# The head and the first two head pairs of a decoder kernel in another order, with a place of its own for the first query weights

## The chip, the cores and the metric

The kernel runs on one Trainium2 chip, on all 8 of its NeuronCores at once. Each core has a tensor engine (PE, whose sequence of weight loads is shown as PEld), a vector engine (DVE), a scalar engine (ACT), GpSimd (POOL) and a sync engine (SP), which here only issues DMAs. The metric is the device time in microseconds of the slowest core. Cores 0 to 3 are one die, 4 to 7 the other.

## What is computed

The reference is a trunk of `DEPTH = 2` layers over 1024 tokens of width 1024, in float32. Layer 0 mixes tokens with forgetting attention, layer 1 with a causal pooling over windows of 2, 4, 8 and 16 tokens; each is followed by an MLP with squared ReLU.

```python
def fox_attention(h, w_qkv, w_f, b_f, w_o):
    q, k, v = jnp.split(h @ w_qkv, 3, axis=-1)          # 16 heads of 64
    log_f = jax.nn.log_sigmoid((h @ w_f + b_f).astype(jnp.float32))
    cum = jnp.cumsum(log_f, axis=1)
    ...
    logits = jnp.einsum('bqhd,bkhd->bhqk', q_i, k) * scale
    logits = logits + (c_i.transpose(0, 2, 1)[..., :, None] - cum_t[..., None, :])
    p = jax.nn.softmax(jnp.where(mask, logits, NEG_INF), axis=-1)
    ...
for i in range(DEPTH):
    h = h + mixers[i % N_MIXERS](rmsnorm(h, norm_mix[i]))
    h = h + sq_relu_mlp(rmsnorm(h, norm_mlp[i]), mlp_w1[i], mlp_w2[i])
return rmsnorm(h, final_norm)
```

## The kernel before, in words

**Tiling.** Each core finishes 128 tokens (and 16 ahead of them, for the pooling windows: 144 query columns) and computes keys and values for all 1024 for itself, so the cores exchange nothing. Every float32 operand is split into a rounded part and a remainder (`_hi`, `_lo`), and each product is three passes of PE: hi by hi, lo by hi and hi by lo. ACT makes the hi part of a weight tile (a copy, L506), DVE the lo part (a subtraction, L789).

**Weights** come as 160 *units* of 512 KB in the order of `unit_order()`. In the stretch of this case they are: unit 0, the keys of head pair 0; unit 1, its queries; unit 2, the queries of pair 1; unit 3, the keys of pair 1; units 4 and 5, queries and keys of pair 2; units 6 and 7, those of pair 3. Up to the output projection they go through a ring of four places (`ring_a`). SP issues the loads in this order, each after a wait: units 1 to 3 for the end of the first values (`proj_full` at 8, which frees the memory of their raw weights), unit u from 4 on for the last use of unit u - 4. `split_until(n)` on ACT and on DVE splits the units below n that aren't split yet; the unit must have landed.

**The head.** PE multiplies the first value weights tile by tile of tokens (in the order `V0_ORDER`), then sums the squares of x (L1316, placed behind the tile that `STAT_BEHIND` names), the keys and queries of pair 0, the gates. Meanwhile DVE and ACT work out the norm's scale, the parts of v, the gate sums, and the parts of k and q. x itself arrives in `x_stage`, eight pieces of 4 KB in each partition; ACT and DVE split it and square it.

**The pairs.** For pair p, PE runs `scores(p)`: eight tiles of 128 keys, and between them the first half of the keys of pair p+1. The scores go round four banks of PSUM, so tile t + 4 waits until ACT has read tile t (`s_used`, two counts a tile: L598, with the decay as bias). Behind scores(p) come the sums of pair p - 1, the queries of p+1, the second half of the keys of p+1 and the product of probabilities and values of pair p - 1. On the other engines pair p needs a chain: ACT copies the logits; DVE takes their maximum over tiles (L929, three steps), POOL over partitions (L463); DVE subtracts it (L934); ACT takes the exponential (L618) in two halves; DVE sums (L948); ACT and DVE split the probabilities (L623, L953). Between them stand the parts of k and q of pair p+1: ACT makes the upper half and the rounded part of q (L534, L540), DVE adds, scales and subtracts (L821, L825, L829).

The order on every engine is written out by hand, with semaphores between engines; nothing is scheduled by a program. ACT's table of functions is loaded by instructions that are put in ahead of the first function that the present table lacks: exponential and logarithm in the gates (L576, L578), exponential again ahead of the first L618.

## Time and profile before

| | |
|---|---|
| three runs | 536.12, 537.3 and 598.43 us; median 537.3 us |
| the profiled execution | 537.99 us; span of its slowest core 536.2 us (core 0), of the others 532.7 to 536.0 us |
| PE, PEld busy | 512.7 us (96%), 475.0 us (89%) |
| DVE, ACT, POOL busy | 397.2 us (74%), 358.9 us (67%), 23.5 us (4%) |
| chain that ended last | PE 76%, DVE 15%, ACT 4%, DMA 2%, issue 2% |
| DMA | 92.11 MB, mean 172 GB/s |

The span runs from the first instruction to the last of a core; the time of a run is some 1.8 us more. "Idle before" is the time for which the engine stood still ahead of an instruction, with the engine or DMA that ended it. PEclk is the clock that PE was granted, as a share of the full 2.4 GHz; 0.50 is 1.2 GHz. Ends of matmuls are modelled: a matmul's shown end lies some 0.16 us behind the start of its successor, so starts tell more than ends.

### The profile page before, as it was taken

To read this page: it belongs to the slowest core of one execution; us is meant where nothing else is said; L and a number is where in the kernel's file an instruction comes from. 1 tells how busy PE (TensorE), PEld (TensorE's weight loads), DVE (VectorE), ACT (ScalarE), POOL (GpSimd) and SP (SyncE) were. 2 spreads that over 40 slices of the span, in tenths; PEclk is the share of its full clock that TensorE was granted. 3 is DMA by queue.
4 is the path that set the end of the run, shared out by engine and by line. 5 is a ranking of instruction groups with operands and counts; after the bars stand their busy time and mean duration, and the time that the engine had idled before them with its cause. 6 is when DMAs were issued, how large, how long until landed. Compare 5 with 4: busy or idle time off the path is not lost.

```text
span 536.2 us, 8481 instructions; the slowest of 8 cores (532.7 to 536.2 us)
## 1 busy us (share of the span) xinstructions
PE 512.7 (96%) x3400; PEld 475.0 (89%) x3400; DVE 397.2 (74%) x542; ACT 358.9 (67%) x609; POOL 23.5 (4%) x33
## 2 busy tenths in 40 slices
PE   4998979999999999999999999999999999999994
PEld 4997858999998999889999999999999878888883
DVE  2975385886178842887869799996777869798883
ACT  6936675952558436569446879893654669898761
POOL 1000101000000000000000050000000000000000
PEclk9999988999999999999999999999999989999998
DMA  8802411120221102213069999979878299999951
GB/s 204 286 23 97 157 45 40 39 79 1 80 78 40 41 0 79 79 40 118 2 184 314 344 356 294 289 219 314 261 266 275 81 304 286 325 339 339 313 198 39
DMA packets 27430, 92.11 MB, mean 172 GB/s; under 512 B 3584, under 2 KB 5120, under 8 KB 27392
## 3 DMA queue, kind: packets, MB, share of 16 engines
q1 hardware_dynamic: 27104, 91.42, 52.6%
q8 instruction: 27, 0.44, 0.4%
q10 hardware_dynamic: 288, 0.16, 0.1%
q14 instruction: 11, 0.09, 0.1%
HBM read 91.04 MB, written 0.52 MB: 171 GB/s over the span
## 4 chain that ended last, share of the span: by engine, by line
PE 76%; DVE 15%; ACT 4%; DMA 2%; issue 2%; SPq 0%; DVEq 0%; ACTq 0%
PE acc L1281 10%; DVE w_lob L789 8%; PE acc L1199 4%; PE acc L1200 4%; PE acc L1201 4%; PE acc L1181 4%; PE acc L1180 4%; PE acc L1179 4%; PE acc L1284 4%; PE acc L1483 3%; PE acc L1484 3%; PE acc L1485 3%; PE acc L1518 3%; PE acc L1516 3%; PE acc L1517 3%
## 5 line engine op out<-in xcount | busy, mean ns | idle before, releaser
L789 DVE TENSOR_TENSOR w_lob<-w_rawb,w_hib 128x1024 fp32r<-128x1024 f32 x138 | 164.1, 1231 | 11.7 <-ACT w_hib L506 11.2
L506 ACT ACTIVATE w_hib<-w_rawb 128x1024 fp32r<-128x1024 f32 x138 | 137.8, 1048 | 4.8 <-DMA w_rawb<-in_weights 4.7
L1281 PE MATMUL acc<-h_parts,w_hib 128*128 128x288 f32 x256 | 62.9, 336 | 0.8 <-DVE act_sb L1026 0.8
L1281 PE MATMUL acc<-hidden_parts,w_hib 128*128 128x288 f32 x256 | 63.0, 340 | 0.0
L1284 PE MATMUL acc<-hidden_parts,w_lob 128*128 128x144 f32 x256 | 58.0, 232 | 0.0
L598 ACT ACTIVATE logit<-acc,neg_decay_cols,key_scale 128x144 f32<-128x144 f32 x128 | 50.2, 485 | 10.4 <-PE acc L1256 4.6
L1284 PE MATMUL acc<-h_parts,w_lob 128*128 128x144 f32 x256 | 55.1, 235 | 0.6 <-DVE h_parts L1012 0.6
L1179 PE MATMUL acc<-w_hia,x_gain_parts 128*128 128x256 f32 x192 | 54.5, 284 | 0.0
L1181 PE MATMUL acc<-w_loa,x_gain_parts 128*128 128x256 f32 x192 | 54.3, 283 | 0.0
L1180 PE MATMUL acc<-w_hia,x_gain_parts 128*128 128x256 f32 x192 | 54.3, 283 | 0.0
L1199 PE MATMUL acc<-x_gain_parts,w_hia 128*128 128x512 f32 x128 | 50.9, 397 | 1.7 <-DVE w_loa L789 1.1
L1200 PE MATMUL acc<-x_gain_parts,w_hia 128*128 128x512 f32 x128 | 50.8, 397 | 0.0
L1201 PE MATMUL acc<-x_gain_parts,w_loa 128*128 128x512 f32 x128 | 50.5, 395 | 0.0
L1284 PEld LDWEIGHTS acc<-hidden_parts,w_lob 128*128 128x128 f32 x256 | 48.5, 191 | 0.2 <-DVE hidden_parts L1017 0.2
L1281 PEld LDWEIGHTS acc<-hidden_parts,w_hib 128*128 128x128 f32 x256 | 47.9, 189 | 0.0
L1284 PEld LDWEIGHTS acc<-h_parts,w_lob 128*128 128x128 f32 x256 | 47.0, 190 | 0.8 <-DVE h_parts L1012 0.8
L1281 PEld LDWEIGHTS acc<-h_parts,w_hib 128*128 128x128 f32 x256 | 46.1, 189 | 1.0 <-issue 1.0
L521 ACT ACTIVATE v_hi<-acc,rstd_col 128x256 fp32r<-128x256 f32 x32 | 14.3, 473 | 36.7 <-PE acc L1181 35.1
L1180 PEld LDWEIGHTS acc<-w_hia,x_gain_parts 128*128 128x128 f32 x192 | 36.8, 192 | 0.1
L1179 PEld LDWEIGHTS acc<-w_hia,x_gain_parts 128*128 128x128 f32 x192 | 36.8, 192 | 0.1
L1181 PEld LDWEIGHTS acc<-w_loa,x_gain_parts 128*128 128x128 f32 x192 | 36.8, 192 | 0.0
L929 DVE TENSOR_TENSOR max_tmp<-logit 128x1152 f32<-128x1152 f32 x8 | 10.9, 1358 | 33.5 <-ACT logit L598 33.5
(205 smaller groups left out, 1209.0 us busy)
## 6 DMA issues: line engine op xcount, KB each, us to landing
w_rawb<-in_weights SPq DMA_DIRECT2D x138, 512.0 KB, 8.1
w_rawa<-in_weights SPq DMA_DIRECT2D x22, 512.0 KB, 3.4
x_stage<-in_x_t SPq DMA_DIRECT2D x7, 512.0 KB, 10.9
w_vg_raw<-in_w_vg SPq DMA_DIRECT2D x7, 136.0 KB, 10.5
residual<-in_x_own SPq DMA_DIRECT2D x1, 576.0 KB, 4.6
gain_row<-in_gain_out SPq DMA_DIRECT2D x1, 512.0 KB, 9.1
out<-y_nat SPq DMA_DIRECT2D x2, 256.0 KB, 2.4
mask_f<-in_mask SPq DMA_DIRECT2D x1, 288.0 KB, 12.3
```

The source lines that it names most:

```text
L506: act.activation(hi[:, :], raw[:, :], ACT.Copy).then_inc(w_hi, 1)
L598: act.activation(lg[:, t * Q2 + half * QN:t * Q2 + (half + 1) * QN], ps[:, c0:c0 + QN], ACT.Identity, bias=ncol[:, t * HEADS + 2 * p + hal ...
L789: dve.tensor_tensor(lo[:, :], raw[:, :], hi[:, :].bitcast(F32), ALU.subtract).then_inc(w_lo, 1)
L1179: pe.matmul(dst, xg_hi_t(k, t * P, P), hi[:, c], start=(k == 0), stop=False)
L1180: pe.matmul(dst, xg_lo_t(k, t * P, P), hi[:, c], start=False, stop=False)
L1181: mm = pe.matmul(dst, xg_hi_t(k, t * P, P), lo[:, c], start=False, stop=(k == KD - 1))
L1199: pe.matmul(bank(proj_bank(n)), hi[:, w], xg_hi_t(k, c * HALF, HALF), start=(k == 0), stop=False)
L1200: pe.matmul(bank(proj_bank(n)), hi[:, w], xg_lo_t(k, c * HALF, HALF), start=False, stop=False)
L1201: mm = pe.matmul(bank(proj_bank(n)), lo[:, w], xg_hi_t(k, c * HALF, HALF), start=False, stop=(k == KD - 1))
L1281: wide = lambda: pe.matmul(dst[:, 0:Q2], hi[:, w], src[:, k * Q2:(k + 1) * Q2], start=first, stop=last)
L1284: mm = pe.matmul(dst[:, 0:QN], lo[:, w], src[:, k * Q2:k * Q2 + QN], start=False, stop=False)
L1483: pe.matmul(bank(c % 4), x_hi, hi[:, w], start=(k == 0), stop=False)
```

## The change

Five things are changed.

1. The squares of x are summed behind the first tile of the last value step (`STAT_BEHIND` 1 to 0).
2. Unit 1 has a place of its own at `LP + 18432`, where pieces 4 to 6 of x lay. SP loads it when seven squares and nine split pieces of x are done, no longer at the end of the values. ACT splits it ahead of the root, DVE after four of the eight v parts.
3. The own tokens (`xr`) are loaded behind units 4 and 5, no longer ahead of them.
4. ACT and DVE have head, pair 0 and pair 1 in another order, written out; `q_parts` is cut in two on both engines. From pair 2 on the order is the old one.
5. A one-element exponential behind the q half of pair 1 brings the table load forward to there.

The program of PE is the same but for the place of the sums of squares; POOL's is the same.

```diff
-STAT_BEHIND = 1
+STAT_BEHIND = 0
...
+        slot_q0 = ring_slot("q0", LP + 18432)
+
         def slot_of(u):
 
+            if u == 1:
+                return slot_q0
             return ring_a[(u + RING_A - 1) % RING_A] if u < FIRST_B else ring_b[(u - FIRST_B) % RING_B]
...
+                    elif u == 1:
+
+                        sp.wait_ge(sq_done, KD - 1)
+                        sp.wait_ge(xg_lo, FIRST_PIECES + KD - 2)
                     elif u:
 
                         sp.wait_ge(proj_full, NT)
...
             for u in range(1, RING_A):
                 load_unit(u)
-            sp.wait_ge(ncol_done, 1)
-            sp.dma_start(xr[:, :], x_own).then_inc(xr_s, 16)
-            for u in range(4, len(UNITS)):
+            for u in range(RING_A, len(UNITS)):
                 load_unit(u)
+                if u == RING_A + 1:
+
+                    sp.wait_ge(ncol_done, 1)
+                    sp.dma_start(xr[:, :], x_own).then_inc(xr_s, 16)
...
+            split_until(2)
             root(0, NT, tok_stat[:, 0:NT], tok_stat[:, NT:2 * NT])
             for t in V0_ORDER:
                 v_part(0, t)
-            split_until(2)
...
             k_part(0, 0)
-            q_parts(0)
+            split_until(3)
+            q_halves(0)
             split_until(4)
+            q_high(0)
             k_part(0, 1)
...
+            act.wait_ge(ncol_done, 1)
+            for t in range(4):
+                logits(0, t)
+            split_until(5)
+            for t in range(4, 6):
+                logits(0, t)
+            split_until(6)
+            for t in range(6, NT):
+                logits(0, t)
+            k_part(1, 0)
+            q_halves(1)
+            act.activation(fin[:, 6:7], ones[:, 0:1], ACT.Exp).then_inc(consts_ready, 1)
+            q_high(1)
+            split_until(7)
+            k_part(1, 1)
+            probs(0, 0)
+            probs(0, 1)
+            for t in range(2):
+                logits(1, t)
+            prob_part(0, 0)
+            for t in range(2, NT):
+                logits(1, t)
+            split_until(8)
+            k_part(2, 0)
+            pack_sums(0)
+            q_halves(2)
+            prob_part(0, 1)
+            q_high(2)
...
+            split_until(6)
+            maximum(0)
+            k_part(1, 0)
+            q_scaled(1)
+            q_low(1)
+            shifted(0, 0)
+            shifted(0, 1)
+            k_part(1, 1)
+            sums(0)
+            prob_part(0, 0)
+            split_until(7)
+            maximum(1)
+            split_until(8)
+            k_part(2, 0)
+            q_scaled(2)
+            prob_part(0, 1)
+            q_low(2)
```

Three places show it, as lists of the instructions of one engine in program order (a number behind a tile's name is its buffer; `x2` is two in a row).

**DVE, from the gate input to the decay columns.** `w_loa` and `w_loq` are lo parts of weight units: before 147 is unit 1, 150 unit 2, 153 unit 3; now `w_loq_207` is unit 1 and stands one row above this piece, between the v parts. Before:

```order
L789 TENSOR_TENSOR w_loa_147<-w_rawa_146,w_hia_148 128x1024
L816 TENSOR_TENSOR k_lo<-acc,k_hi 128x512
L821 TENSOR_TENSOR q_f_113<-acc,q_half 128x144
L825 TENSOR_TENSOR q_f_113<-q_f_113,rstd_row 128x144
L829 TENSOR_TENSOR q_lo_104<-q_f_113,q_hi_102 64x144 x2
L886 TENSOR_TENSOR gate_l<-gate_l,key_cols 128x128
L888 TENSOR_TENSOR gate_a<-gate_a,gate_l 128x128
L894 TENSOR_TENSOR gate_earlier<-gate_earlier,gate_a 128x16 x7
L789 TENSOR_TENSOR w_loa_150<-w_rawa_149,w_hia_151 128x1024
L789 TENSOR_TENSOR w_loa_153<-w_rawa_152,w_hia_154 128x1024
L816 TENSOR_TENSOR k_lo<-acc,k_hi 128x512
L899 TENSOR_TENSOR neg_decay_cols<-key_cols,acc 128x128
```

Now:

```order
L930 SCALAR_TENSOR_TENSOR gate_a<-gate_z,key_cols 128x128
L932 TENSOR_TENSOR gate_l<-gate_l,key_cols 128x128
L934 TENSOR_TENSOR gate_a<-gate_a,gate_l 128x128
L860 TENSOR_TENSOR k_lo<-acc,k_hi 128x512
L833 TENSOR_TENSOR w_loa_150<-w_rawa_149,w_hia_151 128x1024
L865 TENSOR_TENSOR q_f_113<-acc,q_half 128x144
L869 TENSOR_TENSOR q_f_113<-q_f_113,rstd_row 128x144
L943 TENSOR_TENSOR gate_earlier<-gate_earlier,gate_a 128x16 x7
L875 TENSOR_TENSOR q_lo_104<-q_f_113,q_hi_102 64x144 x2
L833 TENSOR_TENSOR w_loa_153<-w_rawa_152,w_hia_154 128x1024
L948 TENSOR_TENSOR neg_decay_cols<-key_cols,acc 128x128
L860 TENSOR_TENSOR k_lo<-acc,k_hi 128x512
```

Unit 2 went ahead of the q parts, the gate sums stand between the halves of the q work, and the decay columns now come ahead of the second k part.

**DVE, from the maximum of pair 0 to the subtraction.** Before:

```order
L929 TENSOR_TENSOR max_tmp_99<-max_tmp_99 128x288
L789 TENSOR_TENSOR w_loa_156<-w_rawa_155,w_hia_157 128x1024
L789 TENSOR_TENSOR w_loa_147<-w_rawa_146,w_hia_148 128x1024
L816 TENSOR_TENSOR k_lo<-acc,k_hi 128x512
L821 TENSOR_TENSOR q_f_113<-acc,q_half 128x144
L825 TENSOR_TENSOR q_f_113<-q_f_113,rstd_row 128x144
L829 TENSOR_TENSOR q_lo_105<-q_f_113,q_hi_103 64x144 x2
L816 TENSOR_TENSOR k_lo<-acc,k_hi 128x512
L934 TENSOR_TENSOR logit_93<-logit_93,max_all 128x1152 x2
```

Now:

```order
L833 TENSOR_TENSOR w_loa_156<-w_rawa_155,w_hia_157 128x1024
L833 TENSOR_TENSOR w_loa_147<-w_rawa_146,w_hia_148 128x1024
L978 TENSOR_TENSOR max_tmp_99<-logit_93 128x1152
L978 TENSOR_TENSOR max_tmp_99<-max_tmp_99 128x576
L978 TENSOR_TENSOR max_tmp_99<-max_tmp_99 128x288
L860 TENSOR_TENSOR k_lo<-acc,k_hi 128x512
L865 TENSOR_TENSOR q_f_113<-acc,q_half 128x144
L869 TENSOR_TENSOR q_f_113<-q_f_113,rstd_row 128x144
L875 TENSOR_TENSOR q_lo_105<-q_f_113,q_hi_103 64x144 x2
L983 TENSOR_TENSOR logit_93<-logit_93,max_all 128x1152 x2
```

The two units (156 and 147: 4 and 5) are split ahead of the maximum, and the second k part has gone behind the subtraction.

**ACT, pairs 0 and 1.** Before:

```order
L534 ACTIVATE q_half<-acc 128x144
L540 ACTIVATE q_hi_103<-q_f_113 64x144 x2
L527 ACTIVATE k_hi<-acc 128x512
L618 ACT_TABLE_LOAD
L618 ACTIVATE logit_93<-logit_93 128x1152 x2
L623 ACTIVATE p_hi_97<-logit_93 128x1152 x2
L598 ACTIVATE logit_94<-acc,neg_decay_cols,key_scale 128x144 x16
L506 ACTIVATE w_hia_151<-w_rawa_149 128x1024
```

Now:

```order
L544 ACTIVATE q_half<-acc 128x144
L644 ACT_TABLE_LOAD
L644 ACTIVATE final_stats<-ones 128x1
L552 ACTIVATE q_hi_103<-q_f_113 64x144 x2
L516 ACTIVATE w_hia_151<-w_rawa_149 128x1024
L537 ACTIVATE k_hi<-acc 128x512
L625 ACTIVATE logit_93<-logit_93 128x1152 x2
L605 ACTIVATE logit_94<-acc,neg_decay_cols,key_scale 128x144 x4
L630 ACTIVATE p_hi_97<-logit_93 128x1152
L605 ACTIVATE logit_94<-acc,neg_decay_cols,key_scale 128x144 x12
L516 ACTIVATE w_hia_154<-w_rawa_152 128x1024
```

The table load stands ahead of the q parts, four of sixteen logits of pair 1 ahead of the first half of the probabilities, twelve behind it; the second half follows further down, behind unit 7 (154) and the q half of pair 2. The second k part of pair 1 now has unit 6 (151) ahead of it.

## Rows read from the trace of the kernel before

**Rows 1.** The longest late wait on PE, whole run: us in total, times, longest.

```profile
PE acc L1251 <- ACT logit L598: 3.0, 1, 3.0
```

**Rows 2.** Timeline of PE: start us, us, engine line, tile, [idle before it].

```profile
37.34 0.50 PE L1199 MATMUL acc<-x_gain_parts,w_hia 128*128 128x512 f32 x1 [0.56 <-DVE v_lo L810]
44.15 0.38 PE L1218 MATMUL acc<-x_gain_parts,w_hia 128*128 128x288 f32 x1 [0.65 <-DVE w_loa L789]
70.45 0.40 PE L1251 MATMUL acc<-q_hi,k_hi 128*128 128x288 f32 x1 [0.43 <-DVE q_lo L829]
74.46 0.39 PE L1200 MATMUL acc<-x_gain_parts,w_hia 128*128 128x512 f32 x1
74.68 0.39 PE L1201 MATMUL acc<-x_gain_parts,w_loa 128*128 128x512 f32 x1
78.11 0.58 PE L1251 MATMUL acc<-q_hi,k_hi 128*128 128x288 f32 x1 [3.04 <-ACT logit L598]
79.39 0.63 PE L1200 MATMUL acc<-x_gain_parts,w_hia 128*128 128x512 f32 x1
79.82 0.63 PE L1201 MATMUL acc<-x_gain_parts,w_loa 128*128 128x512 f32 x1
```

**Rows 3.** Timeline of the SP queue: the loads of units 1 to 3.

```profile
36.82 1.29 SPq L420 DMA_DIRECT2D w_rawa<-in_weights  x3
```

**Rows 4.** Timeline of ACT, head and pairs 0 and 1.

```profile
34.69 0.21 ACT L511 ACTIVATE token_stats<-token_stats 128x8 f32<-128x8 f32 x1 [6.31 <-DVE token_stats L795]
41.69 1.06 ACT L506 ACTIVATE w_hia<-w_rawa 128x1024 fp32r<-128x1024 f32 x1 [2.21 <-DMA w_rawa<-in_weights]
42.96 1.28 ACT L576 ACT_TABLE_LOAD   x1
72.70 2.44 ACT L618 ACTIVATE logit<-logit 128x1152 f32<-128x1152 f32 x2 [0.72 <-DVE logit L934]
75.05 2.20 ACT L623 ACTIVATE p_hi<-logit 128x1152 fp32r<-128x1152 f32 x2
77.15 3.72 ACT L598 ACTIVATE logit<-acc,neg_decay_cols,key_scale 128x144 f32<-128x144 f32 x10
```

**Rows 5.** Timeline of DVE, the same stretch.

```profile
24.16 1.28 DVE L840 SCALAR_TENSOR_TENSOR x_gain_parts<-x_stage,gains,x_gain_parts 128x1024 fp32r<-128x1024 f32 x1
51.29 2.35 DVE L789 TENSOR_TENSOR w_loa<-w_rawa,w_hia 128x1024 fp32r<-128x1024 f32 x2
62.81 1.36 DVE L929 TENSOR_TENSOR max_tmp<-logit 128x1152 f32<-128x1152 f32 x1 [8.37 <-ACT logit L598]
71.32 2.62 DVE L934 TENSOR_TENSOR logit<-logit,max_all 128x1152 f32<-128x1152 f32 x2
```

**Rows 6.** Span and mean granted clock of core 2.

```profile
core 2: 532.8 us, clock 0.990
```

**Rows 7.** Stretches of core 0: length, busy PE, PEld, DVE, ACT, POOL, PEclk, DMA.

```profile
70.00:90.00 20.00, 16.53 (x78) 14.34 (x78) 12.65 (x15) 15.63 (x29) 1.28 (x1) 0.83 0.12 34
76.00:78.00 2.00, 0.00 (x0) 0.00 (x0) 1.93 (x4) 2.00 (x5) 0.00 (x0) 0.85 0.00 0
420.00:440.00 20.00, 18.36 (x117) 15.82 (x116) 14.26 (x37) 12.31 (x34) 0.15 (x1) 0.91 0.61 193
```

**Rows 8.** Stretches of core 2: length, busy PE, PEld, DVE, ACT, POOL, PEclk, DMA.

```profile
70.00:90.00 20.00, 16.96 (x95) 14.71 (x94) 15.27 (x18) 14.12 (x28) 2.05 (x1) 1.00 0.14 47
420.00:440.00 20.00, 18.49 (x97) 15.56 (x97) 13.13 (x36) 13.32 (x35) 0.00 (x0) 0.83 0.78 264
```

**Rows 9.** PE of core 0, then of core 2, at the same matmul.

```profile
53.79 0.47 PE L1199 MATMUL acc<-x_gain_parts,w_hia 128*128 128x512 f32 x1 [1.13 <-DVE w_loa L789]
51.78 0.47 PE L1199 MATMUL acc<-x_gain_parts,w_hia 128*128 128x512 f32 x1 [1.13 <-DVE w_loa L789]
```

**Rows 10.** DMA issues on the page: KB each, median us to landing.

```profile
w_rawb<-in_weights SPq DMA_DIRECT2D x138, 512.0 KB, 8.1
w_rawa<-in_weights SPq DMA_DIRECT2D x22, 512.0 KB, 3.4
```

More of the change, by code:

```diff
@@ new lines, in logits @@
+            def logits(p, t):
+                s = NT * p + t
+                act.wait_ge(s_full, s + 1)
+                for half in range(2):
+                    c0 = (s % 4) * HALF + half * QN
+                    act.activation(logit[p % 2][:, t * Q2 + half * QN:t * Q2 + (half + 1) * QN], ps[:, c0:c0 + QN], ACT.Identity,
+                                   bias=ncol[:, t * HEADS + 2 * p + half:t * HEADS + 2 * p + half + 1],
+                                   scale=key_scale[:, t:t + 1]).then_inc(s_used, 1)
@@ new lines, in _ @@
+            probs(0, 0)
[11 more added lines that the diff above has]
+            q_high(2)
+            for h in range(2):
+                probs(1, h)
+            k_part(2, 1)
+            for h in range(2):
+                prob_part(1, h)
@@ L918, in attn_part, with maximum @@
                                   ALU.subtract).then_inc(o_lo_done, 1)
-            for p in range(PAIRS):
-                lg = logit[p % 2]
+            def maximum(p):
                 n = NT * Q2
@@ new lines, in sums @@
+            def sums(p):
+                n = NT * Q2
+                dve.wait_ge(exp_done, 2 * p + 2)
+                if p:
+                    dve.wait_ge(sum_full, p)
+                for step in range(3):
+                    n //= 2
+                    if step:
+                        dve.wait_ge(sum_step, 3 * p + step)
+                    a = logit[p % 2] if step == 0 else sum_tmp
+                    dve.tensor_tensor(sum_tmp[:, 0:n], a[:, 0:n], a[:, n:2 * n], ALU.add).then_inc(sum_step, 1)
@@ new lines, in _ @@
+            sums(0)
[7 more added lines that the diff above has]
+            q_low(2)
+            shifted(1, 0)
+            shifted(1, 1)
+            k_part(2, 1)
+            inverse_sums(0)
+            sums(1)
+            prob_part(1, 0)
+            prob_part(1, 1)
+            attn_out(0)
+            for p in range(2, PAIRS):
+                maximum(p)
```

170 lines of the change are left out of this document (73 added, 97 removed).

## The prediction

> **What bounds the kernel now.** I read the page first: PE is busy for most of the span and carries most of the chain. So a gain has to be time in which PE stands still or runs slowly. The list of waits on PE comes next: behind the arrival of x, one wait stands out, 3.0 us for logits on ACT [rows 1]. The timeline of PE gives the other pauses in this stretch and their releasers: 0.56 us for the first part of v, 0.65 us for the lo part of unit 1, 0.43 us for the low q part of pair 1 [rows 2], and 1.13 us for the lo parts of units 2 and 3 [rows 9]. The reader should look at starts: the matmul ahead of the long pause starts at 74.68, its successor should start 0.23 later, at 74.91, as the pair of starts ahead of it shows, and it starts at 78.11. That is 3.20 us, 0.16 more than the idle time shown [rows 2]. I add 0.16 to each pause: 0.72, 0.81, 1.29, 0.59 and 3.20, in all 6.6 us.
>
> The windows view shows the second loss. In 70 to 90 us core 0's granted clock averages 0.83 [rows 7]; with two levels, 1.00 and 0.50 (2.4 and 1.2 GHz), that is 20 x 0.17 x 2 = 6.8 us at the lower one. 0.6 us of it lies ahead of 78 [rows 7] with PE idle, so 6.1 us of work ran at it. There, starts lie 0.43 us apart in place of 0.23 [rows 2]: lost are 6.1 x (1 - 0.23/0.43) = 2.85 us. The clock fell during the 3 us pause.
>
> Does time won this early reach the end? Two cores answer. At the same matmul core 2 is 2.0 us ahead of core 0 (51.78 against 53.79) [rows 9]. It had no lower clock in 70 to 90 (1.00) but twice as much of it in 420 to 440 (0.83 against 0.91, 6.8 us against 3.6) [rows 7, 8]. 2.0 + 2.85 - 1.6 = 3.25 us, and its span is 532.8 us, 3.4 us below core 0's 536.2 [rows 6]. The lead was neither lost nor diluted, though the weight stream is dense later on: that stream is released by PE's own progress.
>
> **The change, part by part.** Times "now" are the old ones less what has been won up to there.
>
> *Sums of squares one tile earlier.* Three matmuls fewer stand ahead of them, some 0.37 us (272 columns each, by the 0.23 us of 512 columns 0.12; it lies between none and 0.56, the whole wait). The root and the first v part follow, and the first wait shrinks by 0.37: 0.35 stays.
>
> *Unit 1 in its own place.* Its load waited for the values and was issued with two others at 36.82 [rows 3]; ACT got it at 41.69, after 2.21 us of idling [rows 4]. Now it may start when x piece 6 is split, 24.16 + 1.28 = 25.4 [rows 5]. With the 4.87 us of that old landing it is in at 30.3. ACT splits it in 1.06 us in a pause that lasted 6.31 us and ended at 34.69 [rows 4]; this cover holds for a landing up to 33.2, so 7.8 us after the issue. The median of this ring is 3.4, that of the later one 8.1 [rows 10]; the second would cost 0.3. On DVE the split takes some 1.15 us between v parts and pushes back only the last four, which PE needs behind the queries, some 3.5 us later. The 0.81 us wait goes. Units 2 and 3 are issued at the same instant as before, now as two.
>
> *Head in another order.* Before, DVE came to the splits of units 2 and 3 at 51.29, behind the q parts and the gate sums, and needed 2.35 us for the two [rows 5]. Now unit 2 is split between k and q; unit 3 has some 1.15 us of work less ahead of it. On ACT the unit's split and its wait are gone from ahead of the two table loads, so the first starts at 42.96 - 2.21 - 1.0 - 0.37 = 39.4 and the logarithm ends at 42.5 [rows 4]. From there I count on DVE, with the durations of its timeline (k part 0.6, a split 1.15, q scaling 0.65, gate sums 1.4, low q 0.65): k part 44.0 to 44.6, unit 2 to 46.1 (ACT's split of it ends at 44.9), q scaling and gate sums to 48.2, low q to 48.9, unit 3 to 50.1. PE arrives at its first key step of pair 1 at 53.79 - 0.37 - 0.81 - 1.29 = 51.3. The wait goes, with 1.2 us to spare. The gate sums, at 48.2, are 2.4 us ahead of PE too, and the decay columns no longer stand behind the k part.
>
> *Pair 0.* Units 4 and 5 are split between the logits: ACT needs 0.75 us a tile [rows 4] and PE delivers one every 1.1 us, so the two splits of 1 us delay the last logit by 0.3 us at most. The maximum starts near 60.7 instead of 62.81 [rows 5]; since two splits (2.3 to 2.8 us) have gone from behind it, the low q part is ready at about 65.7. PE wants it at 70.45 - 2.47 - 0.59 = 67.4 [rows 2]. The 0.59 us goes. The table load of 1.28 us [rows 4] falls between the q half (62.5) and q's scaling on DVE (64.6), where ACT waits; uncovered it would cost at most 1.28 of the 1.7 us to spare.
>
> *Pair 1.* Before, PE's fifth score waited for ACT to do the exponentials (72.70, 2.44 us), both halves of the probabilities (75.05, 2.20) and then tile 0 of the logits (77.15) [rows 4]. Now: scores start at 67.4, the k part follows at once to 67.95; the first subtraction (half of 2.62 us from 65.7 on [rows 5]) is done, so exponentials to 70.3, tiles 0 and 1 to 71.8, one half of the probabilities to 72.9, tiles 2 and 3 to 74.4. PE's four steps take 4.46 us [rows 2], so it wants tile 0 at 71.85 (there at 71.05), tile 1 at 73.0, tile 2 at 74.1 (there at 73.6), tile 3 at 75.3. The 3.20 us go, with 0.5 us to spare at the tightest. The deferred second half of the probabilities is wanted by the fifth step of pair 0's values, near 86; it is split at about 84.5. Pair 2's logits start behind pair 1's probabilities at some 91.4, tile 0 is wanted at 92.1: between nothing and 0.3 us, and as one more tile is as tight I take 0.3 for both.
>
> *The clock.* With no pause of 3 us I take it that the fall in 70 to 90 goes too: 2.85 us. But the rows warn: core 2 waited as long (16.96 of 20 us busy) and kept 1.00, and both cores fall in 420 to 440 with PE busy for over 18 of 20 us [rows 7, 8]. So a fall depends on more than the length of a pause, and the late one may last 6.8 us on the slowest core where it now lasts 3.6: 1.6 us back. Core 2 shows the longer one, so I take the 1.6. The Trainium skill (TensorE: Matmul & The Clock Gate, Part 1) says that the full clock is lost after idling, and that the watch runs freely, not from the kernel's start. By its first half alone the late fall of a busy engine would not count and the sum would be 528.5; by the rows it does, and it is 530.1.
>
> *The own tokens' load* is issued behind two units and first used by the output projection; zero. DVE, ACT and SP issue no other instruction more, PE none.
>
> Sum: 0.37 + 0.81 + 1.29 + 0.59 + 3.20 = 6.26, and 2.85 for the clock: 9.1; less 0.3 new stalls: 8.8; less 1.6 for the late fall: 7.2 us. From the profiled 537.99 that is 530.8; this run lies 0.7 above the median, and against the median of 537.3 it is **530.1**, which I forecast.
>
> **The rivals.**
>
> *A, the late fall stays short* on both of the slowest cores (0 and 4): 528.5. For it: core 0 has the short one now. Chance 0.15.
>
> *B, a part of the pauses stays.* For it: several margins above are under 1 us and rest on durations that a neighbour can stretch. One pause of 1 to 3 us in pairs 1 or 2 gives 531 to 533; if it is 3 us, the lower clock may come back with it, 536. Chance 0.20.
>
> *C, the gain is given back in the weight stream* or the change does not shorten PE's waits at all: 537.3. Against it: the two cores above. Chance 0.05.
>
> *D, slower: ACT stands behind unit 6.* `split_until(7)` now comes ahead of the k part and the exponentials, and unit 6 is issued only when PE has done the queries of pair 1, near 62.2. Up to a landing 4.4 us later it costs nothing (the k part waits for PE until 67.4 anyway). At 8.1 us [rows 10] the stall is 3.2 and brings the 2.85 back: 536. From some 9 us it decides against the change; at 11 us it is 539. For it: 8.1 is what the later ring shows. Against it: this ring shows 3.4 [rows 10]. Chance 0.02, and for over 2% slower half of that.
>
> **The numbers.** The forecast's own case has 0.55, and 0.03 is left for more than I see. The range 527.5 to 533.5 holds the forecast, A and most of B, with an error of 1 us on the sum. This kernel's runs can tell about 2% from no change, that is 10.7 us, more than the whole loss on PE counted here: faster than 526.6 has 0.04, slower than 548 0.02, within 0.94.
>
> **What would show it.** The PE timeline of the changed kernel: first wait near 0.2 shown, none for `w_lo`, none for `q_lo` ahead of pair 1, none over 0.3 for logits; PEclk 1.00 from 60 to 110; the sum of squares' end 0.37 earlier; pair 2's scores start 9 us earlier than before. ACT's wait for unit 1 is gone, and that for unit 6 is under 1 us. The forecast is wrong if ACT shows a DMA wait over 2 us near 65, if the clock falls between 70 and 90, or if a shift of 9 us at pair 2 is not there at the output projection.

## The result

| kernel | median, us | range of its runs | ratio to before, 95% interval |
|---|---|---|---|
| before | 536.71 (6 runs) | 536.02 to 598.43 | |
| changed | 528.87 (6 runs) | 528.52 to 547.78 | 0.9852, 0.9841 to 0.9863 |

The changed kernel is 7.8 us faster, 1.5%: a small gain, but its interval is clear of 1. The longest time of each row (598.43 and 547.78 us) comes from an execution in which the cores of one die ran slower than the others throughout; the ratios, and the means over executions below, leave such executions out. The forecast was 530.1 us with a range of 527.5 to 533.5. The profiled execution took 528.67 us, 9.3 less than the profiled one of before.

The span and clock of each core:

```profile
core 0: 526.9 us, clock 0.989
core 1: 524.4 us, clock 0.992
core 2: 525.8 us, clock 0.989
core 3: 526.6 us, clock 0.990
...
core 6: 524.3 us, clock 0.995
```

The list of PE's waits on core 0 (us in total, times, longest) has no line left from the stretch of the change; [rows 1] has no successor. What remains is the arrival and the splitting of the first weights and four short waits later in the run, all of which stood there before too:

```profile
PE acc L1369 <- ACT w_vg_hi L567: 5.9, 1, 5.9
PE acc L1381 <- DVE w_vg_lo L891: 1.1, 1, 1.1
PE acc L1355 <- DVE act_sb L1100: 0.9, 1, 0.9
PE acc L1557 <- DVE mlp_in_parts L1154: 0.9, 1, 0.9
PE acc L1509 <- ACT window_band_hi L766: 0.7, 1, 0.7
PE acc L1358 <- DVE h_parts L1086: 0.6, 1, 0.6
```

The timeline of PE, core 0, at the matmuls that answer to [rows 2] and [rows 9] (first query step, first key step of pair 1, first and fifth score of pair 1), and the first score of pair 2:

```profile
42.86 0.48 PE L1292 MATMUL acc<-x_gain_parts,w_hiq 128*128 128x288 f32 x1
51.29 0.39 PE L1273 MATMUL acc<-x_gain_parts,w_hia 128*128 128x512 f32 x1
67.29 0.29 PE L1325 MATMUL acc<-q_hi,k_hi 128*128 128x288 f32 x1
71.64 0.29 PE L1325 MATMUL acc<-q_hi,k_hi 128*128 128x288 f32 x1
87.36 0.30 PE L1325 MATMUL acc<-q_hi,k_hi 128*128 128x288 f32 x1
```

The last of these and the first step of the output projection in the kernel before, and then that step now:

```profile
96.70 0.30 PE L1251 MATMUL acc<-q_hi,k_hi 128*128 128x288 f32 x1
...
277.27 0.30 PE L1281 MATMUL acc<-attn_out_parts,w_hib 128*128 128x288 f32 x1
```

```profile
267.94 0.30 PE L1355 MATMUL acc<-attn_out_parts,w_hib 128*128 128x288 f32 x1
```

Against before the five starts are earlier by 1.29 (44.15), 2.50 (53.79), 3.16 (70.45), 6.47 (78.11) and 9.34 us (96.70). From there nothing is lost or won: the lead of core 0 is 9.33 us at the first step of the output projection (277.27, now 267.94), 9.34 at the first window product (428.60, now 419.26) and 9.30 at its last matmul (528.50, now 519.20).

Windows of 20 us, core 0 and then core 3 (columns as in [rows 7]):

```profile
30.00:50.00 20.00, 19.92 (x111) 17.82 (x110) 14.84 (x39) 11.29 (x22) 0.00 (x0) 0.91 0.14 54
70.00:90.00 20.00, 20.00 (x118) 17.96 (x117) 16.02 (x20) 15.53 (x31) 2.05 (x1) 1.00 0.16 57
420.00:440.00 20.00, 19.12 (x91) 15.95 (x90) 15.53 (x29) 15.55 (x31) 0.00 (x0) 0.91 0.93 303
```

```profile
30.00:50.00 20.00, 19.71 (x117) 17.33 (x116) 14.77 (x40) 11.02 (x23) 0.00 (x0) 1.00 0.17 54
420.00:440.00 20.00, 19.36 (x81) 16.02 (x80) 14.57 (x27) 14.62 (x28) 0.00 (x0) 0.83 0.96 265
```

In 70 to 90 us PE is busy for all 20 us at a granted clock of 1.00, where it was 16.53 us at 0.83. Core 0 has a new stretch of half clock in 30 to 50 us and kept its late one of 3.4 us; core 3 has none early and 6.8 us late.

**Half clock, core by core.** The same view in steps of 1 us gives every stretch at 0.50 on all 8 cores. They come in pieces of 3.4 us, one or two in a row. Leaving out the last microseconds of the run, where PE ends, the pieces are:

| | near 12 us | near 33 us | 75 to 78 us | 420 to 432 us | sum | mean span, us |
|---|---|---|---|---|---|---|
| before | 1 | 1 | 8 (on 7 cores) | 14 (on 8) | 24 | 533.9 |
| changed | 0 | 3 (on 3 cores) | 0 | 10 (on 8) | 13 | 525.7 |

A piece costs 3.4 x (1 - 0.23/0.43) = 1.6 us, by the two spacings in [rows 2]. The spans bear it out: the changed kernel's cores with one piece took 524.3 to 524.8 us, those with two 525.8 to 526.9. PE's waits behind the sums of squares add up to 6.6 us on core 0 before, but to 5.2 on three other cores; over the eight they fell by 5.8 us in the mean. With 11 pieces less on 8 cores, 1.4 x 1.6 = 2.2, that makes 8.0 us; the mean span fell by 8.2. These are two single executions. Over more executions (those of before beside the experiments, five of the changed kernel) the mean span was 532.9 us before and 525.8 now, 7.1 less. So the profiled execution of before was one of the slower ones, by 1.0 us in the mean of its cores.

### The profile page after: what moved, and what is told of

It is laid out like the page before. It is cut to its first block, busy times and chain, and to the rows that moved or that the text cites. A ratio compares the mean times of both kernels' runs of the same rounds, so it can differ in the third digit from the quotient of the medians.

```text
span 526.9 us, 8483 instructions; the slowest of 8 cores (524.3 to 526.9 us)
## 1 busy us (share of the span) xinstructions
PE 509.2 (97%) x3400; PEld 473.1 (90%) x3400; DVE 396.3 (75%) x542; ACT 358.1 (68%) x610; POOL 22.7 (4%) x33
## 4 chain that ended last, share of the span: by engine, by line
PE 78%; DVE 15%; issue 2%; DMA 2%; ACT 2%; SPq 0%; DVEq 0%; ACTq 0%
PE acc L1355 10%; DVE w_lob L833 8%; PE acc L1274 6%; PE acc L1273 6%; PE acc L1275 6%; PE acc L1255 4%; PE acc L1254 4%; PE acc L1253 4%; PE acc L1358 4%; PE acc L1557 3%; PE acc L1558 3%; PE acc L1559 3%; PE acc L1592 3%; PE acc L1590 3%; PE acc L1591 3%; PE acc L1292 2%
## 5 line engine op out<-in xcount | busy, mean ns | idle before, releaser
L1274 PE MATMUL acc<-x_gain_parts,w_hia 128*128 128x512 f32 x128 | 50.1, 391 | 0.0
L1273 PE MATMUL acc<-x_gain_parts,w_hia 128*128 128x512 f32 x128 | 50.1, 391 | 0.0
L833 DVE TENSOR_TENSOR w_loa<-w_rawa,w_hia 128x1024 fp32r<-128x1024 f32 x21 | 27.5, 1335 | 7.0 <-ACT w_hia L516 6.9
```

What stands on the lines that cost most here:

```text
L833: dve.tensor_tensor(lo[:, :], raw[:, :], hi[:, :].bitcast(F32), ALU.subtract).then_inc(w_lo, 1)
L1273: pe.matmul(bank(proj_bank(n)), hi[:, w], xg_hi_t(k, c * HALF, HALF), start=(k == 0), stop=False)
L1274: pe.matmul(bank(proj_bank(n)), hi[:, w], xg_lo_t(k, c * HALF, HALF), start=False, stop=False)
```

## The experiments

Twelve kernels ran, each beside the kernel before on the same chip (536.7 to 537.05 us there). All are the changed kernel with one thing undone or added, but for the first two, which are halves of the change, and fill_stat_1, which has two things changed. "Piece" below is a piece of half clock as above. The counts of pieces are those of one profiled execution each.

| run | median, us | ratio to before | pieces near 33, at 61 to 79, late; on how many of 8 cores |
|---|---|---|---|
| head_only | 535.2 | 0.9968 (0.9952 to 0.9985) | 2, 5, 7 |
| pairs_only | 533.09 | 0.9925 (0.990 to 0.995) | 0, 2, 6 |
| no_q0_place | 530.47 | 0.987 (0.9834 to 0.9906) | 3, 0, 4 |
| table_late | 529.67 | 0.9862 (0.9833 to 0.989) | 0, 0, 5 |
| unit6_late | 535.32 | 0.9963 (0.994 to 0.9986) | 1, 8, 2 |
| unit6_later | 537.96 | 1.0023 (1.0007 to 1.0038) | 1, 8, 5 |
| stat_1 | 530.57 | 0.9878 (0.9824 to 0.9933) | 0, 0, 6 |
| xr_first | 531.48 | 0.9899 (0.987 to 0.9928) | 2, 1, 6 |
| probs_first | 531.0 | 0.989 (0.987 to 0.991) | 1, 0, 6 |
| fill_late | 527.5 | 0.9814 (0.9785 to 0.9844) | 2, 0, 2 |
| fill_elsewhere | 530.63 | 0.9883 (0.9858 to 0.9909) | 2, 0, 7 |
| fill_stat_1 | 528.07 | 0.9832 (0.9805 to 0.9859) | 0, 0, 1 |

Not in the table are a piece near 12 us on one core each of six of these kernels, and one at 46 us in no_q0_place.

**Only the new head.** ScalarE's and VectorE's pairs 0 and 1 are in the old order, without the early table load.

> The changed kernel with pairs 0 and 1 in the old order on ScalarE and VectorE and the exponential table loaded by itself again; head, place of unit 1 and the sums of squares stay new. My theory (each pause of TensorE counts by its starts, and a lead in the head reaches the end): 0.37 + 0.81 + 1.29 = 2.5 us under the kernel before, so 534.2; the timeline of PE shows the 0.4 and 3.0 us waits of pair 1 again and no wait for weight parts in the head, and most cores show the lower clock for 3.4 or 6.8 us behind the 3 us pause. Rival (a lead in the head is taken back in pair 0, which waits for the chain of ScalarE and VectorE): 536.7, as before.

Measured: 535.2 us, 1.0 over the theory. PE's two waits in the pairs are back to within 0.02 us (core 0):

```profile
67.07 0.40 PE L1303 MATMUL acc<-q_hi,k_hi 128*128 128x288 f32 x1 [0.41 <-DVE q_lo L860]
74.73 0.58 PE L1303 MATMUL acc<-q_hi,k_hi 128*128 128x288 f32 x1 [3.04 <-ACT logit L605]
```

The gain is 1.7 us, between 0.8 and 2.6 by the interval, so the rival (536.7, the lead taken back in pair 0) falls. Over the executions the mean span is 531.3 us against 532.9 of before, 1.6 less. The theory's 2.5 us were the waits of core 0; the waits in the head before were some 2.1 us in the mean of the eight. Behind the wait of 3.04 us PE's clock falls on 5 of 8 cores, for 6.8 us on cores 0 and 1, and these are the slowest two (532.9 and 532.3 us).

**Only the new pairs.** The head is old, with the order of the loads; the pairs and the table load are new.

> The kernel before with only pairs 0 and 1 in the new order and the early table load; the whole head, unit 1's place and the load of the own tokens as before. My theory: 0.59 + 3.20 + 2.85 (clock) less about 0.9 of new short waits (for ScalarE's last logits of pair 0, as units 4 and 5 land behind the own tokens, and for scores of pair 1) = 5.7 under before, 531.0, PEclk 1.00 from 60 to 110 us. Rival (the fall of the clock near 77 us is not tied to the 3 us pause and comes anyway): 2.9 under before, 533.8, with PEclk below 1.00 in 70 to 90.

Measured: 533.09 us, 2.1 over the theory. The two waits of the pairs are gone, and so is the fall of the clock behind the longer one. But 5 of 8 cores have a wait that neither kernel had, of 0.85 to 1.87 us (core 0, PE and then ACT):

```profile
62.51 0.50 PE L1260 MATMUL acc<-x_gain_parts,w_hia 128*128 128x512 f32 x1 [1.19 <-ACT logit L596]
...
57.55 1.06 ACT L508 ACTIVATE w_hia<-w_rawa 128x1024 fp32r<-128x1024 f32 x1 [2.64 <-DMA w_rawa<-in_weights]
```

ACT stands in front of unit 4, which lands only at 57.55, and the logits behind it are late for the keys that use their bank. Cores 1 and 4, with the waits of 1.87 and 1.72 us, have a piece of half clock behind them and are the slowest two (530.8 and 530.2 us). That pointed at part 3 of the change, which the prediction had priced at nothing.

**Part 3 undone.**

```
+            sp.wait_ge(ncol_done, 1)
+            sp.dma_start(xr[:, :], x_own).then_inc(xr_s, 16)
             for u in range(RING_A, len(UNITS)):
                 load_unit(u)
-                if u == RING_A + 1:
-
-                    sp.wait_ge(ncol_done, 1)
-                    sp.dma_start(xr[:, :], x_own).then_inc(xr_s, 16)
```

> All of the change, but the own tokens are loaded ahead of units 4 and 5 as before, so units 4 and 5 are issued only when the decay columns are done (about 51.5 us). Theory: both land some 14 us later than now, the splits between the logits of pair 0 wait, and the score whose bank the keys of pair 1 share shows the wait of 0.85 to 1.9 us near 63 us that the run with only the new pairs showed: 529.8 to 530.8 us. Rival (the load is early enough at 51.5 + 3.4 = 54.9 us for a split at 55.5): 528.9 us, no wait, which would say that the wait in the run with only the new pairs came from the late head.

Measured: 531.48 us, 0.5% over the changed kernel by the ratios, and the same wait on 5 of 8 cores, 0.95 to 2.42 us. SP, ACT and PE of core 0:

```profile
49.55 10.55 SPq L428 DMA_DIRECT2D w_rawa<-in_weights  x3
...
57.22 1.06 ACT L514 ACTIVATE w_hia<-w_rawa 128x1024 fp32r<-128x1024 f32 x1 [3.86 <-DMA w_rawa<-in_weights]
...
62.17 0.80 PE L1271 MATMUL acc<-x_gain_parts,w_hia 128*128 128x512 f32 x1 [2.42 <-ACT logit L603]
```

Issued at 49.55, behind the own tokens, unit 4 is with ACT at 57.22 on core 0 and at 54.10 on core 1, which has no wait. In the changed kernel it is not issued much earlier. There, core 0 issues units 4 and 5 as their places come free:

```profile
50.64 0.81 SPq L428 DMA_DIRECT2D w_rawa<-in_weights  x2
```

PE's first score of pair 0 starts at 50.81 in that profile and at 48.58 in this one. So against PE unit 4 is issued 0.2 us ahead of that score in the changed kernel and 1.0 us behind it here; the 14 us of the expectation took all four loads of the group that starts at 37.22 to be issued there. From its issue to ACT it takes 7.7 us here and at most 4.8 in the changed kernel (issued at 50.64, split at 55.48 without a wait). So 1.1 us of the delay is the issue, and the larger part, 2.8 us, comes behind it. The likely cause is the load of the own tokens, 576 KB, which is ahead of unit 4 in the queue here; no run separates the two parts. The rival falls, and the load's place is worth some 2.5 us once the splits of units 4 and 5 stand between the logits. That is the price on the slowest core: the mean span over the executions is only 0.7 us above the changed kernel's.

**Unit 1 without its own place.** It is loaded with units 2 and 3 again, and split ahead of the gates.

> The changed kernel with unit 1 back in the ring of four: loaded behind the first values, split on ScalarE behind the v parts and on VectorE ahead of the gate steps; all else new. My theory: the wait for its split comes back (0.4 to 0.8 us) and, as the table loads follow 3.2 us later, a wait for unit 3's split of about 0.7: 1.1 to 1.5 over the changed kernel, 530.2. Rival (the new order of the head hides the late unit): 528.9, no wait on PE from 36 to 60 us.

Measured: 530.47 us, with an interval (0.9834 to 0.9906) that holds the changed kernel, so the rows have to decide. Core 0 shows the wait that was removed (0.81 us by my count) in a longer form, and a small one of the expected second:

```profile
44.16 0.37 PE L1284 MATMUL acc<-x_gain_parts,w_hia 128*128 128x288 f32 x1 [1.52 <-DVE w_loa L827]
52.93 0.47 PE L1265 MATMUL acc<-x_gain_parts,w_hia 128*128 128x512 f32 x1 [0.25 <-DVE w_loa L827]
```

The first of them is there on 4 of 8 cores (1.08 to 1.68 us), and behind the 1.68 us of core 6 stands the piece at 46 us; on the other four cores the late unit is hidden, as the rival had it.

**The table load in its old place,** ahead of the exponentials.

> The changed kernel without the one-element exponential: the table load stands ahead of the first exponential of pair 0 again. My theory: the 1.28 us load now lies on ScalarE between the k part (68.1) and the exponentials, tile 0 of pair 1's logits comes at about 72.6 against 71.85 wanted: waits of 0.9 and 0.4 us on PE, 1.3 over the changed kernel, 530.2, no fall of the clock. Rival (the load waits for nothing and hides behind VectorE's subtraction, which ends at the same time): 528.9.

Measured: 529.67 us. The load stands between the k part and the exponentials, and the wait for a logit is 0.7 us on all 8 cores (0.69 on core 0). ACT, and PE behind it, core 0:

```profile
66.27 1.28 ACT L625 ACT_TABLE_LOAD   x1
67.56 2.22 ACT L625 ACTIVATE logit<-logit 128x1152 f32<-128x1152 f32 x2
...
70.65 0.37 PE L1324 MATMUL acc<-q_hi,k_hi 128*128 128x288 f32 x1 [0.69 <-ACT logit L605]
```

Of 1.28 us, 0.85 reach PE (0.69 and the 0.16 of a modelled end), so 0.4 to 0.5 us were to spare there, as forecast ("0.5 us to spare at the tightest"). The second wait of the theory, 0.4 us, did not come. The difference in time, 0.1% by the ratios, is inside their intervals; the row is the proof.

**Both halves of the probabilities ahead of the logits of pair 1.**

```
             for t in range(2):
                 logits(1, t)
             prob_part(0, 0)
             for t in range(2, NT):
                 logits(1, t)
```

became the two `prob_part` calls and then the eight tiles.

> All of the change, but ACT makes both halves of pair 0's probabilities ahead of all of pair 1's logits (2.2 us ahead of tile 0 in place of 1.1 us ahead of tile 2). Theory: PE wants tile 0 of the logits 0.8 us after it is there now and tile 2 about as late, so a wait of 1.5 to 1.9 us for logits near 72 us comes back on every core, and the time is 528.9 + 1.7 = 530.6 us; a granted clock of 0.50 near 75 us on some cores, as behind the waits of 2.4 us and more, would make 532.2. Rival (the freed second table load and the splits moved away suffice, the order of the halves is not needed): 528.9 us and no wait over 0.3 us.

Measured: 531.0 us, a wait for logits of 1.37 to 1.39 us on all 8 cores (72.54 on core 0), and no fall of the clock behind it: the theory's time within 0.4 us, and the rival falls.

**Unit 6 later: rival D's axis.** SP waits, ahead of unit 6, for the last use of unit 3, or for the third score of pair 1.

```
                         if u == 6:
                             sp.wait_ge(*used(U["k", 1]))      # later: sp.wait_ge(s_full, NT + 3)
```

> All of the change, but SP issues the load of unit 6 only when both engines are done with unit 3 (near 67.4 us in place of 62.0), so it lands near 70.8. Theory (the new order has only some microseconds to spare for unit 6, since its split now stands ahead of the exponentials): ACT waits for the landing until about 70.8 instead of going on at 65.1, PE's logit waits in pair 1 come to 2.9 + 1.2 + 0.4 us = 4.5 us, and the time is 533.4 us against 528.9 of the full change. If the clock falls in such a wait as it did before the change, 2.85 us more: 536. Rival (a late load is swallowed, as the order has slack elsewhere): under 530.

> As before, but the load of unit 6 waits until PE has done three scores of pair 1 (near 70 us), 8 us after its present issue. Theory: ACT can go on only near 74; PE waits some 7 us for logits in pair 1, the granted clock falls to 0.50 around 75 to 82 on most cores (2.85 us), together 528.9 + 7.0 + 2.85 = 538.8 us, so slower than the kernel before the change (536.7). That is the point from which my rival D decides. Rival: the clock does not fall and part of the wait is taken back, about 535.

Measured: 535.32 and 537.96 us; the second is slower than before (ratio 1.0007 to 1.0038). On core 0 ACT gets unit 6 at 70.69 and at 73.04 us, and PE waits once, for the k part behind that split (the first run, then the second):

```profile
73.10 0.37 PE L1327 MATMUL acc<-q_hi,k_hi 128*128 128x288 f32 x1 [3.52 <-DVE k_lo L862]
```

```profile
75.45 0.58 PE L1327 MATMUL acc<-q_hi,k_hi 128*128 128x288 f32 x1 [6.37 <-DVE k_lo L862]
70.00:90.00 20.00, 14.55 (x67) 12.57 (x68) 11.32 (x14) 14.60 (x29) 2.05 (x1) 0.83 0.24 79
```

Over the 8 cores the wait is 2.4 to 3.9 us in the first and 5.1 to 6.4 in the second. The clock falls behind it on all 8 cores in both, for 3.4 us in the first and 6.8 in the second. The two smaller waits that I had expected besides (1.2 and 0.4 us) did not come, but for one of 0.3 us on core 2 of the first run.

**Sums of squares one tile later, as before.** `STAT_BEHIND = 1`.

> All of the change, but the squares of x are summed behind the second tile as before. Theory 1: only the first wait grows by 0.37 us: 529.2 us. Theory 2 (the sums one tile earlier are also what brings the period of half clock at 33 to 37 us, which three cores of the changed kernel show and one of the kernel before): the period goes from these cores and returns up to 1.6 us on them; since the slowest core can also be one with a 6.8 us period near 420 us, the time is 528.0 to 529.0 us. Told apart by the granted clock at 30 to 40 us on the 8 cores.

Measured: 530.57 us, with an interval so wide (0.9824 to 0.9933) that it holds the changed kernel and both theories; only the rows can tell them apart. The first wait is 0.56 us on all 8 cores, as in [rows 2]; with the sums one tile earlier it is 0.18 to 0.20 where the timeline lists it. The 0.37 us of the prediction are these. No core has a piece near 33 us, but four have 6.8 us late, so the mean span is the same, 525.6 against 525.7 us. Taking all kernels together, 17 of 80 core profiles with the sums one tile earlier have a piece near 33 us, and 1 of 32 with the sums behind the second tile.

The timeline shows what the cores with a piece have in common. Core 0 of the changed kernel, which has one, and then core 0 of this run, which has none:

```profile
30.73 0.29 PE L1383 MATMUL acc<-w_vg_lo,x_gain_parts 128*128 128x272 f32 x1
31.09 1.95 PE L1390 MATMUL acc<-ones,x_squares_sum 128*128 128x1 f32 x16
```

```profile
30.92 0.29 PE L1383 MATMUL acc<-w_vg_lo,x_gain_parts 128*128 128x272 f32 x1
31.04 1.84 PE L1390 MATMUL acc<-ones,x_squares_sum 128*128 128x1 f32 x16
```

The sums start 0.36 us behind the matmul ahead of them in the first and 0.12 in the second. Where that pause is long enough to be listed, it is a wait for VectorE's running sum of the squares: one tile earlier, PE often comes to it too soon. The distance is 0.28 us or more on 43 of all 112 core profiles (41 of 80 with the sums one tile earlier, 2 of 32 without), and all 18 pieces near 33 us are among these 43; the other 69 have none.

**Filling the two late waits.** That left the late pieces, which every core has in the profiles of before and of the changed kernel. PE waits 0.7 and 0.9 us there, between short matmuls. Five matmuls that nobody reads were put in:

```
+            def fill(b, n):
+                for _ in range(n):
+                    pe.matmul(bank(b), g_t[:, 0:P], g_t[:, 0:HALF], start=True, stop=True)
+
+            fill(6, 3)
             for j in range(KD + WINDOWS_AHEAD):
                 if j < KD:
                     pool_windows(j)
                 if j >= WINDOWS_AHEAD:
                     k = j - WINDOWS_AHEAD
+                    if k == 0:
+                        pe.wait_ge(z_lo_done, 2)
+                        fill(0, 2)
                     pe.wait_ge(m_lo, k + 1)
```

Each has 512 columns; three stand ahead of the first window product and two ahead of the first step of the MLP.

> All of the change, and five matmuls of 512 columns more whose result nobody reads: three on PE ahead of the first window product (near 417 us, where it waits 0.7 us for the band) and two ahead of the first step of the MLP of layer 1 (near 421 us, where it waits 0.6 us). Theory (the late period of half clock, of 3.4 or 6.8 us on every core, comes from the two waits and the short matmuls there, and each 3.4 us of it costs 1.6 us): with the waits filled the period goes or shortens on most cores, and the time is 526 to 528 us, below the changed kernel's 528.9. Rival (the fall does not depend on these 1.3 us of idling, but on the whole stretch or on when it comes): the periods stay as they are, and the time is 528.9 to 529.4 us.

Measured: 527.5 us. Core 0 of this run, and then the same window of the changed kernel:

```profile
416.43 0.85 PE L1601 MATMUL acc<-pool_in_parts 128*128 128x512 f32 x3
...
419.68 0.68 PE L1601 MATMUL acc<-pool_in_parts 128*128 128x512 f32 x2
420.72 0.49 PE L1557 MATMUL acc<-w_hib,mlp_in_parts 128*128 128x512 f32 x1 [0.36 <-DVE mlp_in_parts L1154]
...
415.00:435.00 20.00, 19.64 (x108) 16.25 (x107) 16.54 (x35) 16.52 (x35) 0.00 (x0) 1.00 0.97 305
```

```profile
415.00:435.00 20.00, 18.38 (x101) 15.55 (x102) 13.86 (x36) 14.40 (x38) 0.00 (x0) 0.91 0.82 265
```

PE's busy time in the 20 us rises from 18.38 to 19.64 and the clock stays at 1.00. The late piece is gone on 6 of 8 cores; the mean span is 524.6 us, 1.2 below the changed kernel's. One profile alone would not carry this: unit6_late too has late pieces on only 2 of 8 cores, with both waits unfilled, and the unfilled kernels lie anywhere between 2 and 8. The spans of every execution do carry it. The mean span of the 8 cores is 523.5 to 524.6 us in the four of fill_late and 525.3 to 526.3 in the five of the changed kernel, so that they don't overlap; the means are 1.7 us apart. (The kernel before has 532.4 to 533.5 us on the chip of fill_late, so that chip is no faster one.)

**The same five matmuls where PE has work,** near 405 us.

> All of the change, and the five unread matmuls of 512 columns in a place where PE has work anyway (behind the seventh of the eight output tiles of the first MLP, near 400 us). Theory (filling the two waits is what kept the clock up in the run fill_late): here the waits of 0.7 and 0.6 us near 417 and 421 us stay, the late period of half clock stays on 6 to 8 of 8 cores, and 5 x 0.23 = 1.15 us are added to 528.9: 530.0 us. Rival (the five matmuls kept the clock up only by moving the stretch by a microsecond against the times at which the clock is set): the late periods are rarer here too, and the time is under 529 us.

Measured: 530.63 us, late pieces on 7 of 8 cores, 6.8 us on six of them, mean span 527.2 us (526.5 to 527.2 in its three executions). Its interval and that of fill_late don't meet. So it is the filling that kept the clock, not five matmuls more or a stretch shifted by a microsecond. Core 0:

```profile
420.13 0.30 PE L1509 MATMUL acc<-window_band_hi,pool_z_hi 128*128 128x128 f32 x1 [0.83 <-ACT window_band_hi L766]
...
415.00:435.00 20.00, 18.29 (x101) 15.52 (x101) 12.18 (x36) 12.79 (x35) 0.00 (x0) 0.83 0.73 235
```

**Both: filled, and the sums behind the second tile.**

> The kernel of the run fill_late, but with the squares of x summed behind the second tile as before the change. Theory (each of the two leading causes of half clock is gone, at 0.37 us for the first wait): no period near 33 us on any core, late periods on at most 2 or 3 cores, and the time is 526 to 527.5 us, no more than the 527.5 of fill_late. Rival (as in the run stat_1, a period that is missing at 33 us comes back near 420 us): late periods on 4 cores and more, 528 us and above.

Measured: 528.07 us (0.9805 to 0.9859). No piece near 33 us, one late, one near 12 on the 8 cores; all profiled spans lie between 523.7 and 525.1 us, with the lowest slowest core of all profiles. The median is not under that of fill_late (527.5), and their intervals overlap: which of the two is better is open. Both beat the kernel before by some 9 us. By the times alone the intervals of fill_late and of the changed kernel still touch (0.9785 to 0.9844 against 0.9841 to 0.9863), so the size of the gain, about 0.4%, is uncertain; that there is one rests on the spans above.

## Why the prediction held, and where it did not

**The waits (6.26 us): right, term by term.** The lead grew by 1.29, 2.50, 3.16 and 6.47 us where the prediction had (with the first wait's 0.37) 1.18, 2.47, 3.06 and 6.26. That core 0's lead holds just the 0.37 us of the first term is luck, as the paragraph on the late fall shows; stat_1 shows that term by itself, 0.56 us against 0.18 to 0.20. The replay on the other engines is what made this possible; its instants against core 0's rows:

| | predicted | measured |
|---|---|---|
| unit 1 issued; at ACT | 25.4; by 30.3 | 25.70; 29.88 |
| logarithm ends | 42.5 | 42.56 |
| unit 3's lo part ends, PE comes | 50.1, 51.3 | 49.94, 51.29 |
| maximum of pair 0 starts | 60.7 | 60.41 |
| q_lo of pair 1 ready, PE comes | 65.7, 67.4 | 65.25, 67.29 |
| exponentials end; logits 0, 1; half; 2, 3 | 70.3, 71.8, 72.9, 74.4 | 70.20, 71.65, 72.71, 74.1 |

Rows of ACT and DVE that carry it, answering to [rows 4] and [rows 5]:

```profile
29.88 1.06 ACT L516 ACTIVATE w_hiq<-w_rawq 128x1024 fp32r<-128x1024 f32 x1 [0.56 <-DMA w_rawq<-in_weights]
...
62.32 1.28 ACT L644 ACT_TABLE_LOAD   x1
...
65.06 1.06 ACT L516 ACTIVATE w_hia<-w_rawa 128x1024 fp32r<-128x1024 f32 x1
...
67.99 2.21 ACT L625 ACTIVATE logit<-logit 128x1152 f32<-128x1152 f32 x2
70.10 1.55 ACT L605 ACTIVATE logit<-acc,neg_decay_cols,key_scale 128x144 f32<-128x144 f32 x4
71.52 1.19 ACT L630 ACTIVATE p_hi<-logit 128x1152 fp32r<-128x1152 f32 x1
```

```profile
48.71 1.23 DVE L833 TENSOR_TENSOR w_loa<-w_rawa,w_hia 128x1024 fp32r<-128x1024 f32 x1
...
60.41 1.36 DVE L978 TENSOR_TENSOR max_tmp<-logit 128x1152 f32<-128x1152 f32 x1 [0.22 <-ACT logit L605]
```

**The fall behind the pause (2.85 us): right.** From the fifth score of pair 1 to the first of pair 2 the lead grows from 6.47 to 9.34, by 2.87. No core has half clock near 75 any more. Head_only, unit6_late and unit6_later tie it to the wait. The size is that of core 0, which had two pieces there; in the mean of the eight cores the term is 8 pieces on 8 cores, 1.6 us. (By the prediction's own figures 6.8 less 0.6 us is 6.2 and not 6.1, which moves the term by 0.05.)

**New stalls at pair 2 (0.3 us): wrong.** PE's list of waits has none there, and the lead doesn't shrink by as much as 0.05 us from pair 2 to the output projection. The logits of pair 2 start at 90.17, not at 91.4.

**The late fall (1.6 us): wrong in its place, half right in its size.** The prediction let the slowest core's late half clock grow from 3.4 to 6.8 us. On core 0 it stayed at 3.4, and over the eight cores the late pieces became fewer, 10 in place of 14. Two other cores have 6.8, but those lacked a piece elsewhere. What core 0 paid was a piece at 33.9 us, in a stretch that the prediction left out. It cost some 1.2 us net, since it also swallowed the first wait. Core 0 of before had a piece at 12.6 us, which the changed one has not, and its sums of squares start at 32.61 where 31.09 + 0.37 would be as early as now: 1.15 us. So the two cancel in its span. Rival A's case (the late fall stays short on core 0) is the one that came, and its 528.5 is nearer to 528.87 than the forecast's 530.1. The step that failed is the assumption that every core holds a fixed late loss and that core 0 would take core 2's. The slowest core is a draw among eight, each with one to four pieces in four places.

**The own tokens' load (0 us): no loss came, but the reason given was wrong.** It was judged by the use of the own tokens, and what matters is what stands behind it in SP's queue. Xr_first lost 2.5 us by undoing it. In the whole change the load stands behind units 4 and 5, so the waits did not come up and the error does not show. Pairs_only missed its expectation by 2.1 us for the same reason: 0.9 us was allowed for such waits, and they were up to 1.87 us, with two clock pieces behind the longest.

**Rival D (ACT behind unit 6): did not come, and was priced too high.** Unit 6 was issued at 62.00 and ACT split it at 65.06 without a wait, so the landing took at most 3.1 us. In the changed kernel this issue stands 11.2 us behind PE's first score of pair 0 on all 8 cores, which gives the instant of the undelayed issue in the two delayed runs too (60.85 and 60.36 us on core 0). ACT came to unit 6 9.8 and 12.7 us after it, and PE lost 3.7 and 6.5 us (the waits of 3.52 and 6.37 and the 0.16 of a modelled end). The difference is 6.1 to 6.2 us, on all 16 cores of the two runs: that much landing is free, where the prediction had 4.4. So the stalls are 1.7 us shorter than by its rule, and with 11.4 to 12.7 us on the eight cores the second run took 537.96 us, where the prediction had 539 for 11.

**Against the median.** The sum was made against a run of 537.99 us. Its slowest core had four pieces of half clock, more than any other core in either profile, and the profiled times differ by 9.3 us where the medians differ by 7.8. The sum before its two deductions, 9.1 us, fits the profiled pair; the 7.2 after them fits the medians. That the second agrees is luck, since all of the 1.9 us deducted (0.3 and 1.6) stood for causes that did not act. The sum was read from the slowest core of an execution whose cores were all together slower than usual.

## What to carry to other kernels

- Before costing a reordering, replay the three or four engines around it with durations from the timeline, and write down the spare time at each meeting with the bound engine. Here that gave the lead at each wait within some 0.2 us, and it told which load could be late, though it put the delay that costs nothing 1.7 us too low.
- A row of a timeline that joins several issues (x4) tells the start of the first alone. Look at a narrower stretch before you reckon with the others.
- A load that is moved in a queue is worth what the loads behind it are worth. Look at who is now waiting for them, not at who uses the moved one.
- Where PE is the bound, add its lower clock to the ledger as a thing of its own, core by core. Short waits between thin matmuls can cost more in clock than in idling, and a few unread matmuls in the idle time can give it back. Put them where PE waits: elsewhere they only add their time. To judge such a thing take the spans of all cores over several executions, not one profile.

## What the runs showed of the hardware

**A fall takes less idling than I had thought, and idling alone does not decide it.** In pairs 0 and 1 the longest wait of a core and what followed: 5.1 to 6.4 us, 6.8 us of half clock on 8 of 8 cores; 2.4 to 3.9 us (unit6_late), 3.4 us on 8 of 8; exactly 3.0 us (before and head_only), a fall on 12 of 16, three of them of 6.8 us; 0.85 to 1.87 us (pairs_only), a fall on 2 of the 5 cores that waited, those with 1.72 and 1.87; in xr_first a fall behind 2.42 and none behind 0.95 to 1.29; in the head of no_q0_place a fall behind 1.68 and none behind 1.08 to 1.52; 1.37 (probs_first) and 0.69 us (table_late), none. Near 420 us two waits of 0.7 to 0.8 and 0.4 to 0.9 us, with 18.4 of 20 us busy on core 0, come with a fall on all 8 cores of the changed kernel, and on 70 of the 96 cores of the twelve kernels that don't fill them, 2 to 8 of 8 from kernel to kernel. With the waits filled (19.64 of 20 us busy on core 0) 13 of 16 cores kept the full clock. What tells the cores with equal waits apart is open. The Trainium skill (TensorE: Matmul & The Clock Gate, Part 1) has the full clock lost after idling; the traces agree for the long waits, and near 420 us they show it lost with PE idle for only 1.6 of 20 us.

**One-column matmuls.** The sums of squares, 16 matmuls of one column, take 1.84 to 1.95 us of PE. The pieces near 33 us begin at 32.5 to 34.3, just behind them. The sums alone don't bring the piece: 69 of 112 core profiles have them with no pause ahead, and none of these falls. Of the 43 whose sums start 0.28 us or more behind the matmul ahead of them, 18 do. That the two together are the cause is likely by these counts, and not shown: no run took away the pause or the sums alone.

**Table loads.** The load takes 1.28 us and the next function starts 0.01 us after its end (62.32 and 63.61, with 67.56 behind 66.27 in table_late). The Trainium skill (ScalarE: Activation LUTs, What ACT_TABLE_LOAD costs) has a drain to be added to that; none shows here beside the load.
